# Second attention: the order of scores, turns and values on TensorE turned round in every second item, with values one step later

## The chip, the cores and the metric

The kernel runs on one core of a Trainium2 chip. The metric is the device time of one execution in microseconds (us), as the median of several runs; lower is better. A single execution is also taken by the hardware profiler, and the durations below come from that one. Its times count from the start of its span.

## The reference

The kernel computes two transformer blocks over 1024 positions of width 1024, in float32. The change touches one part of the second block: a sliding-window attention with 16 heads of width 64, in two groups of eight that share keys and values. Positions are cut into 8 blocks of 128; the queries of a block see their own block and the one before it (the first block sees only itself). Cut to what matters:

```python
def block_fn(args):                       # one block of 128 queries, 256 keys
    qn, kn, vn, mn = args
    s = jnp.einsum('bqhgd,bkhd->bhgqk', qn, kn).astype(jnp.float32) + pos_bias
    s = jnp.where(mn[None, None, None], s, NEG_INF)
    m = jnp.maximum(jnp.max(s, axis=-1, keepdims=True), sink)
    p = jnp.exp(s - m)
    p = p / (jnp.sum(p, axis=-1, keepdims=True) + jnp.exp(sink - m))
    return jnp.einsum('bhgqk,bkhd->bqhgd', p.astype(vn.dtype), vn)

o = lax.map(block_fn, (qb, kb, vb, mask))
return (o * jax.nn.silu(z)) @ w_out       # z is the second half of h @ w_in
```

So for each head and block there are scores (queries by keys), a softmax with a sink, the weights times the values, and then a product with silu(z) ahead of the output matmul.

## The kernel before

**Programs and signals.** Each engine has a program written out in full. The program of a stage is made of functions per item, and `pipeline(n, stages)` (line 112) writes them one after another: for a step number s it goes through the list of (lag, function) and calls the function for item s - lag, where there is such an item. An engine does its instructions in exactly that order; where one waits for a signal of another engine, all that stands behind it on the same engine waits too. Engines share nothing but the signals (`wait_ge`, `then_inc`), so the step number of one engine is only its own place in the list.

**Items.** The second attention has 32 items, `ITEMS2` (line 3240): item n is a pair of heads j = n // 4 and a pair of blocks m = n % 4. Items with m = 0 hold the first block, which has 128 keys instead of 256. The scores of items 0 and 1 are made earlier, in the stage ahead.

**What is done with item n**, and the lag at which each engine does it:

- TensorE (PE), lag -1, scores (`pe_score2`, line 3253): twelve matmuls of 64 rows of queries by up to 256 keys, in three terms of high and low parts, for the two heads side by side. The results go to two PSUM halves (a half is 512 columns) out of a ring of four.
- VectorE (DVE), lag 0, `top`: adds the position bias, takes the maximum with the sink, and writes the scores to the tile `tmp` (four buffers, by n % 4); this frees the PSUM halves.
- GpSimd (POOL), lag 0, `sink`, a small sum on the statistics `st`. ScalarE (ACT), lag 0, `act_exps2` (line 3337): four exponentials on `tmp` with their sums, and a small one for the sink.
- POOL, lag 1, `total`: the small sum of both. DVE, lag 2, `norm`: its reciprocal. POOL, lag 2, `norm`: `tmp` times the reciprocal, 128x1024.
- PE, lag 3, turns: eight transposes of 128x128 of `tmp`, four into each of two PSUM halves out of a ring of three. Then the copies of those halves to the tile `ptw` (`turned2`, line 3348, lag 3): the first half by ACT where n is even, by DVE where n is odd, the second half always by DVE.
- PE, lag 4, values: `ptw` against the values, float32, for both heads. The results of an even item and the odd item after it go side by side into one PSUM half, o2. There is one such half (`self.p_out = h[3:4]`), taken at the even item: `take` (line 330) waits until the DVE product of the pair before has freed it.
- For odd n, lag 5, what follows the pair: DVE multiplies o2 with z (tile `zs` or `zsb`, from memory) and frees the half; ACT takes the high part (`o2h`), POOL the low part (`o2l`); SP then loads the z of two pairs later (`sp_z2`, line 3314), waiting for `o2l`.
- SP, lag -5, `fetch`: the queries of a head pair, ahead of their scores.

In each step PE so does the scores of item s + 1, the turns of item s - 3 and the values of item s - 4. Within a step the other engines follow the order of their own list; DVE's is reciprocal, product, top, copies; ACT's is copy, `o2h`, exponentials; POOL's is norm, sink, total, `o2l`.

After the last values PE goes on at once with the output matmuls (`pe_final`, line 3455), whose first operand is `o2h` of the first head pair.

Of the kernel before, what the change touches and what calls it, by code (L numbers as in the profile page):

```python
# [54 lines left out]
class Engine:  # L55
# [40 lines left out]
    def max(self, *a, **k):  # L96
        return self.e.max(*a, **k) if self.e else Ins()  # L97
# [14 lines left out]
def pipeline(n, stages):  # L112

    for s in range(min(lag for lag, _ in stages), n + max(lag for lag, _ in stages)):
        for lag, f in stages:
            if 0 <= s - lag < n:
                f(s - lag)
# [27 lines left out]
class Net:  # L145
# [3123 lines left out]
    def pe_window(self, e):  # L3269
        def score(n):  # L3270

            if n == 4:
                turn(0)
            if n >= 2:
                self.pe_score2(e, n)

        def turned(n):
            if n:
                turn(n)

        def turn(n):
            L = self.tmp[n % 4]
            e.wait_ge(*self.at("soft2", n))
            for odd in (0, 1):
                p = self.take(e, ("p2", n, odd), ring=self.p_turn)
                for i in range(4):
                    ins = e.transpose(p[:, i * 128:i * 128 + 128], L[:, odd * 512 + i * 128:odd * 512 + i * 128 + 128],
                                      self.ident[:, :])
                ins.then_inc(self.sig["prod"].up(("prod", ("p2", n, odd)), *([("l2free", n)] if odd else [])), 1)

        def values(n):
            j, m = self.ITEMS2[n]
            if m % 2 == 0:
                self.take(e, ("o2", n // 2), ring=self.p_out)
            po, P = self.ps(("o2", n // 2)), self.PT2[n % 4]
            e.wait_ge(*self.at("v2"))
            c, v = m % 2 * 256, j // 4 * 512
            for blk, c0, c1, p0 in ((2 * m, 0, 256, 128), (2 * m + 1, 128, 256, 384), (2 * m - 1, 0, 128, 0)):
                if blk < 0:
                    continue  # L3300
                for odd, r in ((0, slice(0, 64)), (1, slice(64, 128))):
                    e.wait_ge(*self.at("p2t", n, odd))
                    k = odd * 512 + p0
                    ins = e.matmul(po[r, c + c0:c + c1], self.V2[:, v + blk * 64:v + blk * 64 + 64], P[:, k:k + c1 - c0],
                                   start=m % 2 == 0 and blk == 2 * m, stop=m % 2 == 1 and blk == 2 * m - 1)
            ins.then_inc(self.sig["prod"].up(("pv2", n)), 1)

        tiles = sorted(self.pool4, key=lambda i: max(x.taken for x in self.halves[2 * i:2 * i + 2]))
        h = [self.halves[2 * i + k] for i in tiles for k in (0, 1)]
        self.p_turn, self.p_out = h[0:3], h[3:4]  # L3310
        self.pool4.extend(self.scored)
        pipeline(32, [(-1, score), (3, turned), (4, values)])

    def sp_z2(self, e, m):
        e.wait_ge(*(self.at("z2lo", m - 2) if m > 1 else self.at("prod", "v2")))
# [6 lines left out]
    def sp_window(self, e):  # L3322
        def stored_low(n):
            if n % 2 and n < 29:
                self.sp_z2(e, n // 2 + 2)

        def fetch(n):
            j, m = self.ITEMS2[n]
            if m:
                return  # L3330
            if j > 1:
                e.wait_ge(*self.at("prod", ("s2", 4 * j - 5)))
                self.sp_queries(e, j)

        pipeline(32, [(5, stored_low), (-5, fetch)])

    def act_exps2(self, e, n):
        L = self.tmp[n % 4]
# [17 lines left out]
    def act_window(self, e):  # L3356
        def exps(n):
            if n >= 2:
                self.act_exps2(e, n)

        def turned(n):
            if n % 2 == 0:
                self.turned2(e, n, 0, self.sig["evac"])

        def stored(n):
            j, m = self.ITEMS2[n]
            if m % 2:
                e.wait_ge(*self.at(*self.QZ))
                e.wait_ge(*self.at("zmul", n // 2))
                e.activation(self.o2h[j][:, m // 2 * 512:m // 2 * 512 + 512], self.zs[n // 2 % 2][:, :], ACT.Copy).then_inc(  # L3370
                    self.sig["ahi"].up(("z2hi", n // 2)), 1)

        pipeline(32, [(3, turned), (5, stored), (0, exps)])

    def dve_window(self, e):
        vec = self.sig["vec"]

        def top(n):

            j, m = self.ITEMS2[n]  # L3380
            L, mm = self.tmp[n % 4], self.st2(n)[0]
            e.wait_ge(*self.at("nsk"))
            e.wait_ge(*self.at("t2", j // 4))
            if n >= 4:
                e.wait_ge(*self.at("l2free", n - 4))
            else:
                e.wait_ge(*self.at("t3free", 20 + n))
            e.wait_ge(*self.at("prod", ("s2", n)))
            for odd, i, k, o in self.each2(n):
                ins = e.tensor_tensor_reduce(  # L3390
                    L[:, k * 256 + o:k * 256 + 256], self.ps(("s2", n, odd))[:, i * 256 + o:i * 256 + 256],
                    self.keys(self.T2[j // 4], (2 * j + odd) % 8, o), -1.0, self.nsk[:, 2 * j + odd:2 * j + odd + 1], ALU.add, ALU.min,
                    mm[:, k:k + 1])
                if i:
                    ins.then_inc(vec.up(("free", ("s2", n, odd)), ("top2", n, odd)), 1)

        def norm(n):
            mm, sm, es, rd = self.st2(n)
            e.wait_ge(*self.at("all2", n))
            e.reciprocal(rd, sm).then_inc(vec.up(("share2", n)), 1)  # L3400

        def turned(n):
            if n % 2:
                self.turned2(e, n, 0, vec)
            self.turned2(e, n, 1, vec)

        def stored(n):
            if n % 2:
                e.wait_ge(*self.at("zs", n // 2))
                e.wait_ge(*self.at("pv2", n))  # L3410
                z = self.zs[n // 2 % 2]
                e.tensor_tensor(z[:, :], z[:, :], self.ps(("o2", n // 2)), ALU.mult).then_inc(
                    vec.up(("zmul", n // 2), ("free", ("o2", n // 2))), 1)

        pipeline(32, [(2, norm), (5, stored), (0, top), (3, turned)])

    def pool_window(self, e):
        def norm(n):
            L3 = self.tmp[n % 4][:, :].rearrange("p (b c) -> p b c", b=4)
            e.wait_ge(*self.at("share2", n))  # L3420
            if n == 0:
                e.wait_ge(*self.at("zero2", 512))
            e.tensor_tensor(L3, L3, self.st2(n)[3].unsqueeze(2).to_broadcast([128, 4, 256]), ALU.mult).then_inc(
                self.sig["gps"].up(("soft2", n)), 1)

        def sink(n):
            j = self.ITEMS2[n][0]
            mm, sm, es, rd = (x.rearrange("p (h i) -> p h i", h=2) for x in self.st2(n))
            e.wait_ge(*self.at("top2", n, 1))
            e.tensor_tensor(es, mm, self.sk[:, 2 * j:2 * j + 2].unsqueeze(2).to_broadcast([128, 2, 2]), ALU.add).then_inc(  # L3430
                self.sig["gps"].up(("sink2", n)), 1)

        def total(n):
            mm, sm, es, rd = self.st2(n)
            e.wait_ge(*self.at("exp2", n))
            e.tensor_tensor(sm, sm, es, ALU.add).then_inc(self.sig["gps"].up(("all2", n)), 1)

        def stored_low(n):
            j, m = self.ITEMS2[n]
            if m % 2:  # L3440
                hs = slice(m // 2 * 512, m // 2 * 512 + 512)
                e.wait_ge(*self.at("z2hi", n // 2))
                e.tensor_tensor(self.o2l[j][:, hs], self.zs[n // 2 % 2][:, :], self.o2h[j][:, hs].bitcast(F32), ALU.subtract).then_inc(
                    self.sig["plo"].up(("z2lo", n // 2)), 1)

        e.wait_ge(*self.at("t3free", 20))
        for c in (0, 512):
            e.memset(self.tmp[0][:, c:c + 128], 0.0).then_inc(self.sig["gps"].up(("zero2", c)), 1)
        pipeline(32, [(2, norm), (0, sink), (1, total), (5, stored_low)])

# [266 lines left out]
```

## Time and profile before

| | us |
|---|---|
| median of 3 runs | 2509.81 (2507.85 to 2510.8) |
| the profiled execution | 2510.84 |
| its span | 2509.0 |
| PE busy | 2409.6 (96%) |
| DVE busy | 1636.5 (65%) |
| ACT busy | 912.8 (36%) |
| POOL busy | 617.9 (25%) |
| mean granted clock of TensorE | 0.987 of full |

The second attention lies between about 2300 and 2404 us of the span. The busy shares are averages over the whole kernel; what the change can do is read from that stretch. A matmul's end is modelled, so successive ones overlap in the timeline: the time a group takes is read from start to start. PEld is the weight load of a matmul, which runs beside it. Names of tiles stand without buffer numbers; all matmuls have line 67 and all transposes line 70, since one helper records them.

### The profile page before, as it was taken

The page shows a single profiled execution, that of the slowest core. Times are in us where ns is not written, and L with a number is a line of the kernel's source. Part 1 is how long each engine was busy: PE and PEld are TensorE (multiplying, and loading weights), DVE is VectorE, ACT ScalarE, POOL GpSimd, SP SyncE. Part 2 cuts the span into 40 slices and gives each one's busy share as a digit, 9 for nine tenths or more (in the row PEclk, how much of TensorE's full clock was granted, in tenths as well). Part 3 has the DMA queues.
Part 4 walks back from the last instruction along what each step waited for, and adds up shares of the span by engine and source line. Part 5 has one row for each costly group of instructions (what it writes and reads, how often), then busy time and mean ns, then how long its engine had stood idle before and what let it go on. Part 6 is the DMA issues. An engine that isn't in the chain of part 4 may idle for free.

```text
span 2509.0 us, 31764 instructions
## 1 busy us (share of the span) xinstructions
PE 2409.6 (96%) x12142; PEld 1968.8 (78%) x12142; DVE 1636.5 (65%) x2749; ACT 912.8 (36%) x1782; POOL 617.9 (25%) x514
## 2 busy tenths in 40 slices
PE   7899999998998999999999998999999999999998
PEld 5688888787886788888888866888877877887777
DVE  4599999476326898887744448585776657102943
ACT  5521222376224333333312144232334236224842
POOL 3157522365443000000000130000000025423963
PEclk9999999999999999999999998999999999999999
DMA  5112233202454366665533142323328214543342
GB/s 193 35 43 68 84 101 97 64 2 101 132 179 118 115 212 186 184 183 153 209 109 111 38 147 59 101 84 101 109 76 335 84 59 135 169 129 116 129 164 101
DMA packets 264178, 302.02 MB, mean 120 GB/s; under 512 B 11256, under 2 KB 216412, under 8 KB 264028
## 3 DMA queue, kind: packets, MB, share of 16 engines
q1 hardware_dynamic: 263716, 299.90, 36.9%
q8 instruction: 98, 1.61, 0.3%
q14 instruction: 52, 0.43, 0.1%
q10 hardware_dynamic: 312, 0.09, 0.0%
HBM read 228.08 MB, written 70.29 MB: 119 GB/s over the span
## 4 chain that ended last, share of the span: by engine, by line
PE 61%; DVE 7%; POOL 3%; ACT 1%; issue 1%; DMA 1%; SPq 0%; DVEq 0%; ACTq 0%; POOLq 0%
PE ps L67 60%; POOL tmp L76 1%; PE ps L70 1%; DVE tmp L76 1%; POOL o2l L76 1%; DVE pwa L76 1%; DVE B2l L76 1%; DVE tmp L103 1%; DVE tmp L79 1%; DVE wl L76 1%; DMA raw<-in_w_ffn_gate 0%; DVE X L79 0%; ACT wh L73 0%; DMA raw<-in_a_w_in 0%; DVE pwb L76 0%
## 5 line engine op out<-in xcount | busy, mean ns | idle before, releaser
L76 POOL TENSOR_TENSOR wl<-raw,wh 128x512 fp32r<-128x512 f32 (+1 forms) x224 | 294.4, 1335 | 1573.6 <-ACT wh L73 1573.5
L73 ACT ACTIVATE wh<-raw 128x512 fp32r<-128x512 f32 (+1 forms) x388 | 226.4, 621 | 238.5 <-PE ps L67 176.0
L67 PE MATMUL ps<-B2h,wh 128*128 128x512 f32 x616 | 243.7, 396 | 11.0 <-DVE tmp L76 9.9
L67 PE MATMUL ps<-B2h,wl 128*128 128x512 f32 x616 | 241.4, 392 | 0.0
L67 PE MATMUL ps<-B2l,wh 128*128 128x512 f32 x616 | 241.4, 392 | 0.0
L73 ACT ACTIVATE tmp<-ps 128x512 f32<-128x512 f32 (+5 forms) x161 | 117.2, 738 | 292.6 <-PE ps L67 273.7
L73 ACT ACTIVATE wh<-ws 128x512 fp32r<-128x512 f32 x152 | 94.5, 627 | 296.7 <-DVE ws L76 266.4
L67 PE MATMUL ps<-ah,wh 128*128 128x512 f32 (+1 forms) x608 | 192.0, 393 | 9.3 <-DVE al L76 5.1
L76 DVE TENSOR_TENSOR tmp<-tmp,ps 128x512 f32<-128x512 f32 x204 | 138.8, 685 | 88.9 <-PE ps L67 70.3
L67 PE MATMUL ps<-B3h,wh 128*128 128x512 f32 x448 | 179.2, 400 | 17.9 <-DVE B3l L76 10.0
L67 PE MATMUL ps<-al,wh 128*128 128x512 f32 (+1 forms) x608 | 190.7, 391 | 0.0
L67 PE MATMUL ps<-ah,wl 128*128 128x512 f32 (+1 forms) x608 | 190.5, 390 | 0.0
L67 PE MATMUL ps<-B3l,wh 128*128 128x512 f32 x448 | 177.0, 395 | 0.0
L67 PE MATMUL ps<-B3h,wl 128*128 128x512 f32 x448 | 176.8, 395 | 0.0
L100 DVE MATCH_REPLACE8 sm<-m,sm 128x384 f32<-128x384 f32 (+2 forms) x192 | 165.8, 867 | 0.0
L97 DVE MAX8 m<-sm 128x8 f32<-128x384 f32 (+2 forms) x192 | 160.1, 871 | 0.0
L67 PEld LDWEIGHTS ps<-B2h,wh 128*128 128x128 f32 x616 | 116.4, 189 | 36.2 <-DVE tmp L76 11.1
L76 DVE TENSOR_TENSOR X<-X,ps 128x1024 f32<-128x1024 f32 (+1 forms) x56 | 59.5, 1068 | 127.0 <-PE ps L67 126.8
L67 PEld LDWEIGHTS ps<-ah,wh 128*128 128x128 f32 (+1 forms) x608 | 113.4, 187 | 35.9 <-issue 10.1
L67 PEld LDWEIGHTS ps<-B2h,wl 128*128 128x128 f32 x616 | 116.5, 189 | 24.6
L67 PEld LDWEIGHTS ps<-B2l,wh 128*128 128x128 f32 x616 | 116.7, 189 | 23.7
L67 PEld LDWEIGHTS ps<-ah,wl 128*128 128x128 f32 (+1 forms) x608 | 113.7, 187 | 24.6 <-issue 0.2
(288 smaller groups left out, 5319.5 us busy)
## 6 DMA issues: line engine op xcount, KB each, us to landing
ada<-in_ada_w SPq DMA_DIRECT2D x48, 512.0 KB, 3.6
raw<-in_w_in SPq DMA_DIRECT2D x37, 512.0 KB, 4.4
raw<-in_a_w_in SPq DMA_DIRECT2D x33, 512.0 KB, 4.5
gates<-tmp SPq DMA_DIRECT2D x32, 512.0 KB, 3.0
raw<-in_w_ffn_gate SPq DMA_DIRECT2D x24, 512.0 KB, 5.3
hd<-tmp SPq DMA_DIRECT2D x22, 512.0 KB, 4.2
gf<-hd SPq DMA_DIRECT2D x22, 512.0 KB, 7.0
raw<-in_a_w_out SPq DMA_DIRECT2D x20, 512.0 KB, 3.4
```

The source lines that it names most:

```text
L67: return self.e.matmul(*a, **k) if self.e else Ins()
L70: return self.e.transpose(*a, **k) if self.e else Ins()
L73: return self.e.activation(*a, **k) if self.e else Ins()
L76: return self.e.tensor_tensor(*a, **k) if self.e else Ins()
L79: return self.e.scalar_tensor_tensor(*a, **k) if self.e else Ins()
L97: return self.e.max(*a, **k) if self.e else Ins()
L100: return self.e.match_replace(*a, **k) if self.e else Ins()
L103: return self.e.tensor_tensor_reduce(*a, **k) if self.e else Ins()
```

## The change

The list of PE is written out as a loop. The values have lag 5 instead of 4. In even steps the order stays scores, turns, values; in odd steps it is reversed: values, turns, scores. What follows the values on the other engines (the product on DVE, `o2h` on ACT, `o2l` on POOL, the load of z on SP) gets lag 6 instead of 5, at the same place in its list. Nothing else differs.

```diff
--- before.py
+++ after.py
@@ -3309,7 +3309,11 @@
         h = [self.halves[2 * i + k] for i in tiles for k in (0, 1)]
         self.p_turn, self.p_out = h[0:3], h[3:4]
         self.pool4.extend(self.scored)
-        pipeline(32, [(-1, score), (3, turned), (4, values)])
+        for step in range(-1, 37):
+            order = ((-1, score), (3, turned), (5, values))
+            for lag, f in order[::-1] if step % 2 else order:
+                if 0 <= step - lag < 32:
+                    f(step - lag)
 
     def sp_z2(self, e, m):
         e.wait_ge(*(self.at("z2lo", m - 2) if m > 1 else self.at("prod", "v2")))
@@ -3332,7 +3336,7 @@
                 e.wait_ge(*self.at("prod", ("s2", 4 * j - 5)))
                 self.sp_queries(e, j)
 
-        pipeline(32, [(5, stored_low), (-5, fetch)])
+        pipeline(32, [(6, stored_low), (-5, fetch)])
 
     def act_exps2(self, e, n):
         L = self.tmp[n % 4]
@@ -3370,7 +3374,7 @@
                 e.activation(self.o2h[j][:, m // 2 * 512:m // 2 * 512 + 512], self.zs[n // 2 % 2][:, :], ACT.Copy).then_inc(
                     self.sig["ahi"].up(("z2hi", n // 2)), 1)
 
-        pipeline(32, [(3, turned), (5, stored), (0, exps)])
+        pipeline(32, [(3, turned), (6, stored), (0, exps)])
 
     def dve_window(self, e):
         vec = self.sig["vec"]
@@ -3412,7 +3416,7 @@
                 e.tensor_tensor(z[:, :], z[:, :], self.ps(("o2", n // 2)), ALU.mult).then_inc(
                     vec.up(("zmul", n // 2), ("free", ("o2", n // 2))), 1)
 
-        pipeline(32, [(2, norm), (5, stored), (0, top), (3, turned)])
+        pipeline(32, [(2, norm), (6, stored), (0, top), (3, turned)])
 
     def pool_window(self, e):
         def norm(n):
@@ -3446,7 +3450,7 @@
         e.wait_ge(*self.at("t3free", 20))
         for c in (0, 512):
             e.memset(self.tmp[0][:, c:c + 128], 0.0).then_inc(self.sig["gps"].up(("zero2", c)), 1)
-        pipeline(32, [(2, norm), (0, sink), (1, total), (5, stored_low)])
+        pipeline(32, [(2, norm), (0, sink), (1, total), (6, stored_low)])
 
 
 
```

## Rows read from the trace of the kernel before

**Rows 1.** Table of stretches: start:end, length, busy us (instructions) by engine, PEclk, DMA share, GB/s

```profile
2308.00:2311.40 3.40, 3.40 (x24) 2.66 (x24) 2.73 (x12) 2.94 (x14) 2.24 (x4) 0.53 0.09 35
...
2300.00:2404.00 104.00, 95.71 (x979) 74.54 (x978) 89.25 (x335) 82.97 (x303) 86.69 (x107) 0.98 0.32 107
2390.00:2400.00 10.00, 7.41 (x69) 5.11 (x68) 8.04 (x25) 6.29 (x22) 9.39 (x11) 1.00 0.12 34
```

**Rows 2.** Chain of waits over the second attention: shares by line; then start, us, what

```profile
by line: POOL tmp L76 28.4%; PE ps L67 26.3%; POOL o2l L76 12.9%; DVE tmp L103 11.3%; POOL st L76 6.5%; PE ps L70 4.0%; DVE zs L76 3.8%; DMA qd<-tmp 2.3%; issue 2.0%; DVE st L88 1.1%; ACT tmp L73 0.8%; DVE zsb L76 0.6%; DVE st L103 0.3%; DV
...
2315.16 0.69 DVE zs L76
```

**Rows 3.** Timeline, one period: start, us, engine, line, op, out<-in, xcount [idle before <-releaser]

```profile
2388.89 0.67 DVE L76 TENSOR_TENSOR zs<-zs,ps 128x512 f32<-128x512 f32 x1
...
2391.26 0.20 POOL L76 TENSOR_TENSOR st<-st,sk 128x4 f32<-128x4 f32 x1 [0.32 <-DVE st L103]
...
2391.56 1.27 POOL L76 TENSOR_TENSOR o2l<-zs,o2h 128x512 fp32r<-128x512 f32 x1
...
2394.64 0.20 POOL L76 TENSOR_TENSOR st<-st,sk 128x4 f32<-128x4 f32 x1
...
2395.03 0.18 DVE L88 RECIPROCAL st<-st 128x4 f32<-128x4 f32 x1 [0.36 <-POOL st L76]
2395.12 0.67 DVE L76 TENSOR_TENSOR zsb<-zsb,ps 128x512 f32<-128x512 f32 x1
...
2395.85 0.63 PEld L67 LDWEIGHTS ps<-ptw,v2f 128*64 128x64 f32 x8 [0.25 <-DVE zsb L76]
```

**Rows 4.** Timeline of all engines, the end of the stretch

```profile
2398.25 1.09 PE L67 MATMUL ps<-ptw,v2f 128*64 128x256 f32 x12
...
2399.46 0.69 DVE L76 TENSOR_TENSOR zs<-zs,ps 128x512 f32<-128x512 f32 x1 [0.41 <-PE ps L67]
2400.18 0.63 ACT L73 ACTIVATE o2h<-zs 128x512 fp32r<-128x512 f32 x1 [1.66 <-DVE zs L76]
...
2400.46 1.09 PE L70 MATMUL ps<-ident,tmp 128*128 128x128 f32 x8 [1.12 <-POOL tmp L76]
2400.89 1.27 POOL L76 TENSOR_TENSOR o2l<-zs,o2h 128x512 fp32r<-128x512 f32 x1 [0.48 <-ACT o2h L73]
...
2403.51 0.50 PE L67 MATMUL ps<-o2h,wh 128*128 128x512 f32 x1
```

**Rows 5.** Timeline of PE, values, scores and turns

```profile
2322.79 0.87 PE L67 MATMUL ps<-ptw,v2f 128*64 128x256 f32 x8
2323.59 0.39 PE L67 MATMUL ps<-k2h,q2h 64*128 64x256 f32 x2
...
2342.88 1.09 PE L70 MATMUL ps<-ident,tmp 128*128 128x128 f32 x8
2343.90 1.09 PE L67 MATMUL ps<-ptw,v2f 128*64 128x256 f32 x12
2344.92 0.39 PE L67 MATMUL ps<-k2h,q2h 64*128 64x256 f32 x2
2345.15 0.28 PE L67 MATMUL ps<-k2l,q2h 64*128 64x256 f32 x2
...
2345.83 1.09 PE L70 MATMUL ps<-ident,tmp 128*128 128x128 f32 x8
```

**Rows 6.** Timeline of ACT, a copy of an even item and the next instruction

```profile
2343.57 0.60 ACT L73 ACTIVATE ptw<-ps 128x512 f32<-128x512 f32 x1 [0.28 <-PE ps L70]
2344.07 0.50 ACT L73 ACTIVATE tmp<-tmp,st 128x256 f32<-128x256 f32 x1
```

**Rows 7.** Timeline of PE, the start of the stretch

```profile
2307.76 0.39 PE L67 MATMUL ps<-k2h,q2h 64*128 64x256 f32 x2 [2.07 <-DVE st L103]
...
2308.99 1.97 PE L70 MATMUL ps<-ident,tmp 128*128 128x128 f32 x8
...
2312.03 0.39 PE L67 MATMUL ps<-k2h,q2h 64*128 64x256 f32 x2
```

## The prediction

> **What bounds the kernel now.** I read the table of stretches first, then the chain of waits, then the engines' timelines over the 104 us of the second attention, the only stretch that the change touches. The table shows four engines nearly full: PE 95.71 of 104 us, DVE 89.25, POOL 86.69, ACT 82.97 [rows 1]. PE's share is not the bound: the chain of waits over this stretch puts POOL first, 28.4% on the normalising product `tmp` alone and 12.9% on `o2l`, against 26.3% for PE's matmuls [rows 2], and most of PE's share lies before 2315 and after 2400.
>
> I call scores S, turns T, values V, and the product of o2 with z the *product*. One period is two items. Between two products, from 2388.89 to 2395.12, the reader sees the loop that sets it [rows 3]: product start to POOL's sink sum 2.37 (POOL waits 0.32 for DVE's top, which DVE runs behind the product), to `o2l` 0.30, through `o2l` and the next norm to the sink sum 3.08, to DVE's reciprocal 0.39, to the next product 0.09: 6.23 us. A pair whose first block has only 128 keys is shorter; from the first product, 2315.16 [rows 2], to the thirteenth, 2388.89 [rows 3], twelve periods take 73.73 us, 6.144 each. PE has slack in it: V of an even item waits 0.25 us for the product at 2395.85 [rows 3].
>
> That wait is the important row. One PSUM half holds the o2 of two items; V of an odd item fills it, the product frees it, V of the next even item takes it. Product start to V start is 0.73 us [rows 3], and V start to product start 1.21 us (2398.25 to 2399.46) [rows 4], of which V itself is 1.02 [rows 5]. Before, S and T stand on PE between these two V's, 0.91 + 1.02 = 1.93 us of other work [rows 5].
>
> **The change, part by part.** No instruction and no DMA is added or removed; all is order.
>
> *PE's order.* An even step s does S(s+1), T(s-3), V(s-5); the odd step after it V, T, S. So V of the odd item is the last thing of an even step and V of the next even item the first thing of the odd one: nothing lies between them, and PE stops for 1.21 - 1.02 + 0.73 = 0.92 us at each product. T(s-3) and S(s+1) of the odd step are queued behind it on PE.
>
> *Who waits for them.* In odd steps ACT does three things in this order: copy of T(s-3)'s first half, `o2h` of the product, exps(s). The old lag put `o2h` in even steps, in which ACT has no copy. Now `o2h` stands behind a copy that waits for a turn that waits for a V that waits for the product. POOL's `o2l` waits for `o2h`, and the next norm stands behind `o2l`. From the start of a product:
> - to V 0.73 [rows 3];
> - V to T 1.02, 0.80 if it is a first block (2322.79 to 2323.59) [rows 5];
> - T start to ACT's copy 0.69 (2342.88 [rows 5] to 2343.57 [rows 6]);
> - copy to ACT's next instruction 0.50 [rows 6];
> - `o2h` start to `o2l` start 0.71 (2400.18 to 2400.89) [rows 4];
> - `o2l`, norm, sums, reciprocal, next product 3.08 + 0.39 + 0.09 = 3.56 [rows 3].
>
> The sum is 7.21, or 6.99 with a first block, which is every second period: 7.10 on average, 0.96 more than before. V straight to T is not in the trace. V to S and T to V both take 1.02 [rows 5]; the gap between the first pair of S and the others, 0.23 against 0.14 (below), bounds what another change of shape may take away or add at some 0.2 us, 0.82 to 1.22, which is 2.4 us down or up over twelve periods. I take 1.02, the rows themselves.
>
> *Is anything later than this chain?* PE itself: 0.73 + 1.02 + 1.02 (T) + 0.91 (S) + 0.80 (second S) + 1.02 (T) + 1.21 = 6.71, so PE idles about half a microsecond more. DVE is busy 89.25 of 104 us [rows 1], 5.3 us of a period of 6.14, so it has more room in 7.1. ACT: exps(s) start behind `o2h` at 3.6 and take four times 0.5 [rows 6] and a small one, to 5.8; POOL wants them for a total at 6.9. The old covers stay: S needs top from a step earlier, and each norm still starts before its T is due.
>
> *Fetches.* SP's z load stands behind `o2l` as before; two periods (14 us) part it from its use. In odd steps the q fetch now stands behind the z load and its wait for `o2l`, a step later than before, but it is issued four steps before its scores. I cost both at nothing; uncovered they would be seen as PE waiting for a DMA.
>
> *Balance of DVE.* Products move to steps in which DVE copies one half instead of two. Its top still stands behind the product in the same step, so POOL's wait of 0.32 [rows 3] stays, which is the most that it could have bought; and `o2l` now comes later than that wait ends. I cost it at nothing.
>
> *Start.* Up to 2312.03 PE does the same work. Then T, S, S, T, V follow without a wait: V(1) starts at 2312.03 + 1.02 + 0.91 + 0.80 + 1.02 = 2315.78, the first product 1.21 later, 2316.99 instead of 2315.16: +1.8 us.
>
> *Twelve periods.* 12 x 7.10 = 85.2 against 73.73: +11.5 us.
>
> *End.* From the thirteenth product (0): V(26), T(28), T(29), V(27) run on PE until 4.81; `o2l` at 3.65, norm(30), and the last total bring the reciprocal of item 31 to 6.96 and the product behind it to 7.06; V(28) 7.79, T(30), T(31) at 9.61 (its norm, begun at 7.2, is done by then), V(29) 10.63, product 11.84, V(30) 12.57, V(31) to 14.61. Before, 2388.89 [rows 3] to the first output matmul at 2403.51 [rows 4] is 14.62: no difference. The output stage is a PE chain and moves as a whole.
>
> *The clock.* Ahead of S(5) PE idled 2.07 us; at 2308 to 2311.4 the granted clock is 0.53 of full, the 1.2 GHz level, and T takes 1.97 instead of 1.09 [rows 7, 5, 1]. Near the end, with idle times such as 1.12 us [rows 4], it stays at 1.00 though PE is busy only 7.41 of 10 us [rows 1]. In the new end PE idles 4.81 to 7.79, 2.98 us, nearest the first row, so I charge one such stretch, 3.4 x 0.47 = 1.6 us (bounds 0 and 2). The idle time of a new period, about 1.4 us, is nearest the second row: no charge.
>
> Sum: 1.8 + 11.5 + 0 + 1.6 = +14.9. The profiled execution took 2510.84 us (span 2509.0), 1.03 over the median of 2509.81; so 2525.7 for such a one and 2524.7 as a median. With V-to-T and clock at their bounds: 2521 to 2528.
>
> **Rivals.**
> *PE's stop alone counts* (15%). If ACT gets to `o2h` in time, for example because T's first half ends earlier than its row says, the period is PE's 6.71 or 6.49, on average 6.60: 12 x 0.46 = 5.5, with start and clock 8.9, so 2518.7. For it: only 0.5 us separates the two loops. Against: every link of the longer one is a row.
>
> *The clock falls in every period* (10%). V and the half turn at the lower level cost some 1.5 us more on the chain, 12 x 1.5 = 18 on top: 2543. For it: idle of 2.07 was enough once. Against: the tail at full clock [rows 1].
>
> *Faster, by fewer changes of matmul shape* (6%). Six changes among the shapes of S, T and V per period become four. After V the first pair of S takes 0.23 (2344.92 to 2345.15), the five others 0.14 each [rows 5], so two changes saved are about 0.2 us, 3 us over sixteen periods: 2506.6. It decides only if PE is the bound and V(even) never finds its half taken, that is if the product were done before PE gets there; PE's 92% in [rows 1] speaks for it, the 0.25 us wait in [rows 3], with 1.93 us of cover still there, against. The Trainium skill (TensorEngine Tiling (Array Packing), Key Properties) says that changing the tiling mode drains TensorE; by it alone this rival would be the forecast. Its agreement here is in part: S after V shows a gap, V after T none (1.02 for eight transposes of 0.13).
>
> *No change* (4%): the time lost is taken from slack at the end of the kernel: 2509.8. Against: the output stage follows PE's last V directly at 2403.51 [rows 4].
>
> The forecast has the other 65%. I call 0.2%, 5 us, the least that can be told from no change; forecast, first and second rival are slower: 90%; same 4%, faster 6%. The range 2517 to 2529 leaves out the clock rival, no change and faster, 20%.
>
> **What would show it.** Right: V of even items waiting about 0.9 us or more for the product in every period; ACT's copy waiting for PE and `o2h` directly behind it; POOL idle 0.75 to 1 us before `o2l`; products 7.0 and 7.2 us apart in turn; DVE and PE both less full over a stretch about 13 us longer. Wrong: products 6.1 apart; POOL never waiting for `o2h` (then the first rival); a granted clock near half in the middle of the stretch (the second); or the even V finding its half free.

## The result, and the profile after

The changed kernel takes 2525.16 us (median of 4 runs, 2522.15 to 2526.39), the kernel before 2510.13 in the runs beside it: a ratio of 1.0058, with a 95% interval from 1.0046 to 1.007. That is 15 us slower. The forecast was 2524.7 in a range from 2517 to 2529. The span of the profiled execution went from 2509.0 to 2524.1 us. A ratio in this text is the one that belongs to the interval beside it; it is not the quotient of the two medians, and differs from that by up to 0.0008.

The stretch table of the changed kernel, columns as in [rows 1]: first the second attention up to the first output matmul, then 80 us in its middle, then 8 us near its end.

```profile
2300.00:2419.00 119.00, 94.45 (x980) 74.88 (x979) 91.40 (x335) 80.21 (x303) 87.56 (x107) 0.97 0.27 94
2320.00:2400.00 80.00, 64.07 (x708) 50.96 (x707) 66.76 (x249) 58.28 (x227) 63.69 (x79) 1.00 0.29 103
2410.00:2418.00 8.00, 6.75 (x52) 5.37 (x54) 3.00 (x5) 1.75 (x3) 3.66 (x3) 0.79 0.20 62
```

The stretch ends at 2418.5 instead of 2403.5. The engines' busy times are nearly what they were (PE 94.45 us in 119, against 95.71 in 104; DVE 91.40 against 89.25; POOL 87.56 against 86.69 [rows 1]), and DVE and POOL do as many instructions (335 and 107): nothing was added, it is waiting. The granted clock is 1.00 in the middle and 0.79 of full from 2410 to 2418.

The chain of waits over the stretch, for [rows 2], with the first product from DVE's timeline, DVE's copies ahead of it, and one period in full:

```profile
by line: PE ps L67 21.8%; POOL tmp L76 20.8%; POOL o2l L76 13.4%; PE ps L70 10.3%; ACT ptw L73 6.2%; ACT o2h L73 5.5%; DVE zs L76 4.3%; DVE zsb L76 3.8%; POOL st L76 3.5%; issue 2.8%; DVE tmp L103 2.6%; DMA qd<-tmp 2.3%; DVE ptw L85 1.3%; A
```

```profile
2317.35 0.66 DVE L76 TENSOR_TENSOR zs<-zs,ps 128x512 f32<-128x512 f32 x1
```

```profile
2316.14 0.95 DVE ptw L85 x2
...
2345.75 0.69 DVE zs L76
2346.48 1.09 PE ps L67 x12
2347.57 0.60 PE ps L70 x4
2348.19 0.60 ACT ptw L73
2348.79 0.53 ACT o2h L73
2349.39 1.29 POOL o2l L76
2350.68 1.85 POOL tmp L76
2352.53 0.32 POOL st L76 x2
2352.96 0.68 DVE zsb L76
```

The new loop stands in one column: product 0.73, V 1.09, half a turn (four of the eight transposes) 0.62, the copy on ACT 0.60, `o2h` 0.60, `o2l`, norm, sums, reciprocal, next product. Two lines, `ACT ptw` with 6.2% and `ACT o2h` with 5.5%, are not among those that [rows 2] lists. From 2345.75 to 2352.96 is 7.21 us; the period after it, with a first block, is 7.00 (to 2359.96). The first product starts at 2317.35 and the thirteenth at 2402.61: twelve periods take 85.26 us, 7.105 each.

The waits themselves, in the timeline of all engines:

```profile
2353.69 0.63 PEld L67 LDWEIGHTS ps<-ptw,v2f 128*64 128x64 f32 x8 [1.70 <-DVE zsb L76]
...
2354.49 1.09 PE L70 MATMUL ps<-ident,tmp 128*128 128x128 f32 x8
...
2355.19 0.60 ACT L73 ACTIVATE ptw<-ps 128x512 f32<-128x512 f32 x1 [1.97 <-PE ps L70]
2355.68 0.62 ACT L73 ACTIVATE o2h<-zsb 128x512 fp32r<-128x512 f32 x1
...
2356.38 1.29 POOL L76 TENSOR_TENSOR o2l<-zsb,o2h 128x512 fp32r<-128x512 f32 x1 [0.69 <-ACT o2h L73]
```

The weight load of an even item's V now waits 1.70 us for the product where it waited 0.25 [rows 3, near the end of the stretch], ACT's copy 1.97 us for the turn where it waited 0.28 [rows 6], and `o2h` follows the copy without a gap. POOL waits 0.69 us for `o2h`; in the other periods, whose V is a full one, 0.91.

The end of the stretch, for [rows 4 and 7]:

```profile
2402.61 0.67 DVE L76 TENSOR_TENSOR zs<-zs,ps 128x512 f32<-128x512 f32 x1
...
2410.39 1.20 PE L67 MATMUL ps<-ptw,v2f 128*64 128x256 f32 x8 [3.02 <-DVE zsb L76]
...
2411.52 3.26 PE L70 MATMUL ps<-ident,tmp 128*128 128x128 f32 x16
...
2418.54 0.50 PE L67 MATMUL ps<-o2h,wh 128*128 128x512 f32 x1
```

PE idles 3.02 us ahead of V(28), the values of item 28. The turns behind it, sixteen transposes, take 3.26 us; at the full clock sixteen take 2.00 (in the experiment that fills this idle time, below). From the thirteenth product to the first output matmul is 15.93 us, before 14.62 [rows 3, 4].

### The profile page after: what moved, and what is told of

Its sections match the earlier page's. It is cut to its first block, busy times and chain, and to the rows that moved or that the text cites. A ratio compares the mean times of both kernels' runs of the same rounds, so it can differ in the third digit from the quotient of the medians.

```text
span 2524.1 us, 31751 instructions
## 1 busy us (share of the span) xinstructions
PE 2410.1 (95%) x12142; PEld 1968.8 (78%) x12142; DVE 1640.1 (65%) x2749; ACT 910.5 (36%) x1782; POOL 619.7 (25%) x514
## 4 chain that ended last, share of the span: by engine, by line
PE 62%; DVE 7%; POOL 2%; ACT 2%; issue 1%; DMA 1%; SPq 0%; DVEq 0%; ACTq 0%; POOLq 0%
PE ps L67 61%; PE ps L70 1%; POOL tmp L76 1%; DVE tmp L76 1%; POOL o2l L76 1%; DVE pwa L76 1%; DVE B2l L76 1%; DVE tmp L79 1%; DVE wl L76 1%; DMA raw<-in_w_ffn_gate 0%; DVE X L79 0%; ACT wh L73 0%; DVE pwb L76 0%; DMA raw<-in_a_w_in 0%; DVE XO L79 0%
```

## The experiments

Theory: the two V's that now stand side by side on PE have the product between them, because they belong to different pairs and share one PSUM half; and through ACT's list the stop reaches `o2h`, `o2l` and so POOL's loop. Rivals: the stop of PE alone; the later lags; the reversed order as such; fewer changes of matmul shape as a gain. Each of the first four experiments edits the changed kernel in one place, and all four ran on the same chip, with 2510.76 us for the kernel before.

**`o2h` ahead of the copy on ACT.**

```diff
-        pipeline(32, [(3, turned), (6, stored), (0, exps)])
+        pipeline(32, [(6, stored), (3, turned), (0, exps)])
```

> The changed kernel with o2h ahead of the copy in ACT's list; all else as changed, PE's stop at the product too. Chain theory (product, V, T, copy, o2h, o2l): the copy leaves the chain, POOL no longer waits for o2h, and the loop through PE alone remains, 6.71 us and 6.49 with a first block, 6.60 on average against 7.10: twelve periods take 79 us instead of 85, some 2519 us in all. Rival, that PE's stop at the half is the whole loss and ACT's order plays no part: nothing changes, 7.10 and 2525. Rival, that the order of PE is harmless and ACT's list is the whole loss: back to about 6.2 and 2511.

Measured: 2518.74 us, a ratio of 1.003 to the kernel before (1.002 to 1.004). The chain of waits of this kernel, start, us, what:

```profile
2331.75 0.59 DVE zs L76
2332.38 1.09 PE ps L67 x12
2333.47 1.02 PE ps L70 x8
2334.49 1.60 PE ps L67 x24
2336.09 1.02 PE ps L70 x8
2337.12 1.04 PE ps L67 x12
...
2338.26 0.70 DVE zsb L76
2339.00 0.87 PE ps L67 x8
2339.87 1.02 PE ps L70 x8
2340.89 0.93 PE ps L67 x12
2341.85 0.48 DVE tmp L103
...
2343.55 1.08 DVE ptw L85 x2
...
2344.84 0.58 DVE zs L76
```

The copy and `o2h` are gone from the chain, and POOL too. In a period with full V's the loop is PE itself: product, V, T, two S (24 matmuls in 1.60 us), T, V, product, 6.58 us. After a first block PE is 0.2 us earlier and DVE's list (top, then two copies) sets the product, 6.50 us. So 6.54 on average where the chain theory said 6.60: of the 0.96 us that a period had lost, 0.56 are gone. In the other 0.40 PE's stop is still there: 0.91 and 0.86 us ahead of the two V's at 2332.38 and 2339.00, where the prediction had 0.92. Both rivals fall: ACT's order does play a part, and it is not the whole.

**The old order on PE, with the new lags.**

```diff
-            for lag, f in order[::-1] if step % 2 else order:
+            for lag, f in order:
```

> The changed kernel with PE in the old order (scores, turns, values) in every step, but with the new lags 5 and 6. Chain theory: 1.9 us of S and T stand between the two V's again, so V does not wait; the copy does not hang on the product. Products lie in odd steps, where no item has a first block, so each period is the longer one of before, 6.23: twelve take 75 us, 2511 to 2513 in all. Rival, that the later lag is what costs (longer start and end, o2h behind a copy): 7 us or more over before, 2517 to 2525.

Measured: 2514.08 us, ratio 1.0005 (0.9996 to 1.0015). First and thirteenth product of this kernel, from DVE's timeline:

```profile
2316.34 0.69 DVE L76 TENSOR_TENSOR zs<-zs,ps 128x512 f32<-128x512 f32 x1 [0.16 <-PE ps L67]
...
2391.32 0.67 DVE L76 TENSOR_TENSOR zs<-zs,ps 128x512 f32<-128x512 f32 x1
```

74.98 us for twelve periods, 6.248 each, where 6.23 was expected. The lags cost nothing that the timing can tell from no change. In the trace they shift time about. From S(5), the scores of item 5, to the first product it is 9.31 us (2307.03 to 2316.34), 1.91 more than before (2307.76 to 2315.16). The twelve periods are 1.25 us longer in all, as expected: products have moved to steps without a first block, whose shorter top had made every second period shorter. From the thirteenth product to the first output matmul, at 2404.38, it is 13.06 us, 1.56 less than before.

**The even steps reversed instead of the odd ones.**

```diff
-            for lag, f in order[::-1] if step % 2 else order:
+            for lag, f in order if step % 2 else order[::-1]:
```

> The changed kernel with the reversed order in the even steps instead of the odd ones, new lags kept. The values that now stand side by side belong to one pair (even item, then odd item), so the product is not between them, and T, S, S, T, some 3.8 us, lie between one pair and the next. Just as many changes of matmul shape as in the changed kernel. Chain theory: no wait at the half, periods of 6.23, 2510 to 2513. Rival, that turning the order round is itself what costs (turns later, copies late): stays near 2520 to 2525.

Measured: 2512.45 us, ratio 1.0005 (0.9996 to 1.0014). First and thirteenth product:

```profile
2315.81 0.66 DVE L76 TENSOR_TENSOR zs<-zs,ps 128x512 f32<-128x512 f32 x1
...
2390.52 0.66 DVE L76 TENSOR_TENSOR zs<-zs,ps 128x512 f32<-128x512 f32 x1
```

74.71 us, 6.226 each. The same order turned round as often, with the same four changes of shape a period, but the adjacent V's belong to one pair: the loss is gone. The weight load of an even V waits 0.24 us for the product (at 2335.20, for example), not 1.70. So it is not the reversal but which V's it brings together.

**Two PSUM halves for o2.**

```diff
-        self.p_turn, self.p_out = h[0:3], h[3:4]
+        self.p_turn, self.p_out = h[0:2], h[2:4]
```

> The changed kernel with two PSUM halves for o2 and two instead of three for the turns. Order and lags are as changed. Chain theory: V of an even item finds a free half, PE does not stop, ACT's copy comes long before the product; periods of 6.23, 2511 to 2514. Rival, that the third half of the turns was what kept copies and turns apart: the turns now wait for their copies, and the time stays at 2520 or more. Rival, that the order itself costs: 2525.

Measured: 2511.95 us, ratio 1.0005 (0.9995 to 1.0014). First and thirteenth product:

```profile
2316.86 0.66 DVE L76 TENSOR_TENSOR zs<-zs,ps 128x512 f32<-128x512 f32 x1
...
2391.80 0.67 DVE L76 TENSOR_TENSOR zs<-zs,ps 128x512 f32<-128x512 f32 x1
```

74.94 us, 6.245 each. Here the order, the lags and ACT's list are all those of the changed kernel; only the halves are dealt out differently, and with the shared half the loss is gone. From 2320 to 2380 the trace shows no wait of PE for the product. Together with the reversal of the other steps this shows the cause from two sides. The third half of the turns was not needed in this order.

**The idle time near the end filled.** Ahead of V(28), ten matmuls whose result nobody uses:

```diff
+                if step == 33 and lag == 5:
+                    for odd in (0, 1):
+                        e.wait_ge(*self.at("free", ("s2", 31, odd)))
+                    for i in range(10):
+                        e.matmul(self.ps(("s2", 31, 0)), self.o2h[0][:, 0:128], self.o2h[0][:, 0:512], start=True, stop=True)
                 if 0 <= step - lag < 32:
```

> The changed kernel with ten matmuls added, of a high part of finished output against itself, 128x512 each, into a PSUM half that is free by then, ahead of the values of item 28, where PE idles 3 us near the end of the stretch. They end before the product for which PE waits there. If the lower clock after that idle time is what made the end longer by 1.3 us, the granted clock stays at 1.00 over the last 8 us and the way from the thirteenth product to the first output matmul is 14.6 us instead of 15.93. Rival, that the end is longer for another reason (order of the last items): 15.9 stays.

One execution, 2527.0 us, which says nothing on 1 us; the trace does. PE's timeline and a stretch of the table:

```profile
2410.06 2.56 PE L67 MATMUL ps<-o2h 128*128 128x512 f32 x10
2413.15 0.87 PE L67 MATMUL ps<-ptw,v2f 128*64 128x256 f32 x8 [0.53 <-DVE zsb L76]
2413.95 2.00 PE L70 MATMUL ps<-ident,tmp 128*128 128x128 f32 x16
```

```profile
2411.00:2418.00 7.00, 5.61 (x46) 4.06 (x46) 3.34 (x6) 1.31 (x3) 4.47 (x4) 1.00 0.11 37
```

The clock stays at full, V(28) still waits for the product (0.53 us), and sixteen transposes take 2.00 us instead of 3.26. The first output matmul starts at 2419.72, 14.36 us after the thirteenth product at 2405.36, against 15.93 without the filling: 1.57 us are the clock's.

**POOL's list: the sink sum last.** The kernel before, with one edit:

```diff
-        pipeline(32, [(2, norm), (0, sink), (1, total), (5, stored_low)])
+        pipeline(32, [(2, norm), (1, total), (5, stored_low), (0, sink)])
```

> The kernel before with one edit: POOL's list is norm, total, o2l, sink instead of norm, sink, total, o2l. If the loop of before is, as the prediction has it, product, top, sink sum, o2l, norm, total, reciprocal, then o2l need no longer wait for top, which stands behind the product: POOL loses its wait of 0.32 and part of the way from the sums to the reciprocal. POOL's own work is then 2 x 1.85 + 2 x 0.30 + 1.24 + 0.25 = 5.8 us a period, DVE's the same, PE's 5.9: I expect 5.95 instead of 6.14, twelve times 0.2, some 2 us less than before. Rival, that PE is what bounds before: nothing changes.

Measured: 2505.03 us against 2510.59, a ratio of 0.9978 (0.9969 to 0.9987): faster than both kernels. The same 60 us in the middle of the stretch, in the table of the kernel before and of this one:

```profile
2320.00:2380.00 60.00, 57.36 (x613) 44.75 (x612) 55.95 (x213) 52.66 (x198) 54.91 (x70) 1.00 0.39 133
```

```profile
2320.00:2380.00 60.00, 60.00 (x646) 47.20 (x646) 59.25 (x228) 55.06 (x209) 58.20 (x75) 1.00 0.34 118
```

The period went from 6.144 to 5.80 us (twelve in 69.62, 2312.34 to 2381.96), a larger gain than I expected. PE is now busy in all 60 us: this is the floor of PE's own work in the old order, two each of S, T and V (0.91, 1.02 and 1.02, 5.90 us) or 0.2 less with a first block. The expected 5.95 had left the first blocks out of PE's 5.9. In the pair of profiled executions 2.85 us of the 7.3 by which the span differs lie ahead of S(5) (2304.91 against 2307.76), as far apart as the changed kernel with and without the filling (2310.88 and 2308.00), which have the same code up to there; about 4.5 are the edit's.

**The same on POOL, with the even steps reversed.** The edit of the third experiment and, with lag 6, that of the one above.

> The kernel with even steps reversed (values of one pair side by side, lags 5 and 6) and POOL's list as norm, total, o2l, sink. Its period without the second edit was 6.23, set by the loop through top and the sink sum; with that edit POOL and DVE have 5.8 us of work each and PE, with four changes of shape instead of six, some 5.7: 5.9 expected, 12 x 0.33 = 4 us less than the same order without the edit, some 2 to 3 us less than the kernel before. If the saved changes of shape on PE are worth anything, it shows here against the kernel before with the same edit on POOL, by up to 1 us.

Measured: 2505.83 us, ratio 0.9982 (0.9973 to 0.9991). The same stretch:

```profile
2320.00:2380.00 60.00, 58.60 (x650) 47.44 (x648) 59.26 (x233) 55.81 (x210) 58.49 (x74) 1.00 0.36 125
```

5.744 us a period (twelve in 68.93). PE is below full again, 58.60 of 60, and DVE is next at 59.26. So in the traces the reversed order takes 0.06 us off a period where PE was the bound; then DVE and POOL set it (the chain of waits from 2320 to 2380 holds no work of PE). Over sixteen periods that is 1 us, which these runs can't tell from nothing.

## Why the prediction came out

*The stop at the shared half.* As predicted: V(even) behind V(odd), the product between. Shown by two experiments that take it away: one reverses as many steps but brings other V's together, the other keeps order, lags and lists and gives o2 a second half. Both are back at 6.23 to 6.25 us a period.

One reading ahead of it was off. The wait of 0.25 us at 2395.85 [rows 3], called the important row, lies behind the last scores. In the middle of the stretch before, where S still stands between the V's, the V of an even item waits for nothing in all but one period from 2320 to 2380, and PE's slack (2.64 us in 60, in the table above) is mostly a wait for DVE's top ahead of S:

```profile
2334.63 0.87 PE L67 MATMUL ps<-ptw,v2f 128*64 128x256 f32 x8
2335.80 0.39 PE L67 MATMUL ps<-k2h,q2h 64*128 64x256 f32 x2 [0.29 <-DVE st L103]
```

The sum did not use this wait, as its stop is added up from the other rows; of the rivals only the argument against the faster one leaned on it.

*The way on through ACT to POOL.* Each link was taken from a row before and is found again: product to V 0.73, V to T 1.02 (2360.69 to 2361.71 below), T to the copy 0.70 (2354.49 to 2355.19), copy to `o2h` 0.49, `o2h` to `o2l` 0.70. The two periods were forecast at 7.21 and 6.99 and are 7.21 and 7.00; twelve at 85.2, measured 85.26. That the whole chain counts, and not PE's stop alone, is shown by putting `o2h` ahead of the copy.

*PE's own loop* was sized at 6.71 and 6.49. Without the copy in the chain it came to 6.58 and 6.50. Two things were off. The first S I put at 0.91 and the second, right behind it, at 0.80; PE's timeline of the changed kernel shows both at about 0.82 (2355.52 to 2356.34 to 2357.15), since the last pair of the first S has no gap behind it. And after a first block it is DVE's list that sets the product, a loop that I had dismissed because DVE had more room on average.

```profile
2355.52 0.39 PE L67 MATMUL ps<-k2h,q2h 64*128 64x256 f32 x2
2355.74 0.28 PE L67 MATMUL ps<-k2l,q2h 64*128 64x256 f32 x2
...
2356.22 0.28 PE L67 MATMUL ps<-k2h,q2l 64*128 64x256 f32 x2
2356.34 0.28 PE L67 MATMUL ps<-k2h,q2h 64*128 64x256 f32 x2
...
2357.15 1.09 PE L70 MATMUL ps<-ident,tmp 128*128 128x128 f32 x8
2358.17 1.09 PE L67 MATMUL ps<-ptw,v2f 128*64 128x256 f32 x12
2360.69 1.09 PE L67 MATMUL ps<-ptw,v2f 128*64 128x256 f32 x12 [1.43 <-DVE zs L76]
2361.71 1.10 PE L70 MATMUL ps<-ident,tmp 128*128 128x128 f32 x8
```

*Shapes.* V to S had shown a gap, and T to S shows it too: 0.22 from the first pair to the second, 0.12 between pairs within. S to S shows none (2356.22, 2356.34), V to T none (1.02 us), T to V none (2357.15 to 2358.17). The Trainium skill (TensorEngine Tiling (Array Packing), Key Properties) has it that a change of tiling mode drains TensorE; these rows agree for changes into and out of S, 0.1 us each, and show nothing between T and V. Two S together so save 0.19 us a period, as the rival had it. PE did not need them: it stood waiting at the half.

*Start.* Forecast +1.8; the first product is 2.2 later (2317.35 against 2315.16), of which 0.24 lie ahead, since S(5) starts at 2308.00 instead of 2307.76. V(1) starts at 2315.94, where 2315.78 was forecast. The remaining 0.2 are DVE's two copies, which by the chain (2316.14) end just ahead of the product. This later start is the lag's and not the order's: the old order with the new lags has 9.31 us from S(5) to the first product, the changed kernel 9.35.

*End.* Forecast no difference but for the clock, +1.6; measured +1.3. Filling the idle time puts the clock's part at 1.57; without it the end takes 14.36 us, where 14.61 was forecast. (The lag alone had shortened the end to 13.06: the forecast, which walked through the new end step by step, holds both that gain and what the stops cost.) The charge for the clock was right and its reason shown: after 3.02 us of idle PE the granted clock was 0.50 from 2411 to 2414, the 1.2 GHz level, much as it was 0.53 after 2.07 us ahead of S(5) [rows 1, 7]. In the middle of the stretch PE idles 1.4 us in every period (1.43 at 2360.69 above) and the clock stays at 1.00, as the row of the old end had suggested [rows 1].

*Fetches and DVE's balance* were costed at nothing, and no engine waits for a DMA in the periods. The lags alone measure 1.0005 (0.9996 to 1.0015).

*The sum.* 2.2 at the first product, 11.5 over twelve periods and 1.3 at the end are 15.0 at the first output matmul; the output stage moved as a whole, 15.1 in the span.

*DVE's product ahead of top* was read as a wait of 0.32 that stays [rows 3]. That held for the changed kernel. In the kernel before, POOL's order alone was worth more: the sink sum put last took 0.34 off a period, where I had expected 0.2.

## What to carry to other kernels

Where an order is turned round to bring like work together, ask which two pieces become neighbours: if the second needs what another engine must do with the first, the engine stops for that whole trip, and a ring of one buffer makes it so even if the data are independent. Then follow the stop through every in-order list that holds something waiting for it; some 6 to 7 of the 15 us lost here came from one copy that stood ahead of `o2h` on ScalarE. And an engine that the chain of waits puts first (POOL here) is worth a look at the order of its own list before another engine's order is touched.

## What was not expected

Moving one small sum to the end of POOL's list made the kernel 0.22% faster (0.13 to 0.31), with a period of 5.80 us in which PE is never idle, though PE, DVE and POOL then all have between 58.2 and 60 us of work in 60.
